# Gate and up of FFN 1 as seven block products instead of eight, with the tokens in two halves

## The chip, the cores and the metric

The kernel runs on all 8 cores of one Trainium2 chip. Its time is the device time of the slowest core in microseconds. A core has TensorE (PE, whose weight loads are shown apart as PEld), VectorE (DVE), ScalarE (ACT), GpSimd (POOL) and SyncE (SP), which here issues nearly all transfers.

## What is computed

One step of a decoder layer: half a SwiGLU FFN (FFN 1), a mixer of two attention branches, half a second SwiGLU FFN, and a last norm. The change is in FFN 1:

```python
def swiglu(x, w_gate, w_up, w_down):
    return (jax.nn.silu(x @ w_gate) * (x @ w_up)) @ w_down
...
    h = x + 0.5 * swiglu(rmsnorm(x, lp['norm_ffn1']), lp['ffn1_w_gate'], lp['ffn1_w_up'], lp['ffn1_w_down'])
    u = rmsnorm(h, lp['norm_mix'])
```

The width is 1024, the hidden width 2816 (22 chunks of 128), and there are 1024 prompt tokens and 8 sample tokens. Everything is fp32.

## The kernel before

Each core computes FFN 1, the keys and the values for all 1024 prompt tokens and its own sample token (1026 columns), and the rest for its own 128 tokens. Activations lie transposed, features on partitions and tokens on columns. In FFN 1 and in the projection that follows it every operand is split into an upper part in fp32r and the lower rest in fp32r, and mm3 forms a product with three matmuls: upper weights by upper and by lower activations (L605, L606), lower weights by upper activations (L607).

The tokens are three tiles of 342 columns (TILES). For a pair of hidden chunks, gate_up computes gate and up of one chunk after the other: for each tile 8 k steps x 3 matmuls into bank t (gate) and bank 3 + t (up). ScalarE takes silu of the gate (L1124), VectorE multiplies (L1465), ScalarE makes the upper part (L1128), VectorE the lower part h_lo (L1467). down() then computes 24 blocks of 6 matmuls, 8 output chunks x 3 tiles, and VectorE adds each block to x (L1472). There are 11 pairs; gate and up of a pair run before the down of the pair ahead of it.

Weights come as units of 128x1024 (512 KB) through two raw buffers into a ring of four. SP loads a unit once the one two places ahead is split. POOL makes both parts of nearly all units (L545, L548). The order on each engine is that of the code; semaphores count up.

At the start, the first gate and up run on raw x times the gains, while VectorE and ScalarE find the norm's factor rstd beside them; it is applied to the results. u is normalized only for the pairs that follow. After FFN 1, 12 projections of 24 matmuls on all tokens (latent, rope key, keys of group 0; c = 0 to 3 for each tile), then the values of group 0 with the activations as the stationary operand and 256 weight columns moving (L735 to L737). Then own tokens alone are treated, with plain fp32 matmuls (L774), fed by ow units of 512 KB in a ring of 15; units 0 to 5 lie where x was, units 6 and 7 where raw was, and the rest wait for the values' end.

## Time and profile before

| | before |
|---|---|
| runs | 1247.9 us median of 3 (1201.43, 1247.9, 1332.3) |
| the profiled execution | 1200.91 us; span of its slowest core 1198.7, spans of all cores 1180.4 to 1198.7 |
| busy of the slowest core | PE 1153.2 (96%), PEld 1111.2, DVE 462.2 (39%), ACT 238.6 (20%), POOL 323.9 (27%) |
| instructions | 18013, of them 7735 matmuls |
| DMA | 115.30 MB, mean 96 GB/s |

Matmuls are pipelined, so the busy time of a group holds overlaps; the price of a matmul is the distance of one start to the next. Idle time of an engine that isn't the bottleneck costs nothing.

### The profile page before, as it was taken

To read this page: it belongs to the slowest core of one execution; us is meant where nothing else is said; L and a number is where in the kernel's file an instruction comes from. 1 tells how busy PE (TensorE), PEld (TensorE's weight loads), DVE (VectorE), ACT (ScalarE), POOL (GpSimd) and SP (SyncE) were. 2 spreads that over 40 slices of the span, in tenths; PEclk is the share of its full clock that TensorE was granted. 3 is DMA by queue.
4 is the path that set the end of the run, shared out by engine and by line. 5 is a ranking of instruction groups with operands and counts; after the bars stand their busy time and mean duration, and the time that the engine had idled before them with its cause. 6 is when DMAs were issued, how large, how long until landed. Compare 5 with 4: busy or idle time off the path is not lost.

```text
span 1198.7 us, 18013 instructions; the slowest of 8 cores (1180.4 to 1198.7 us)
## 1 busy us (share of the span) xinstructions
PE 1153.2 (96%) x7735; PEld 1111.2 (93%) x7735; DVE 462.2 (39%) x876; ACT 238.6 (20%) x505; POOL 323.9 (27%) x187
## 2 busy tenths in 40 slices
PE   4899999999999999999999999999979998999997
PEld 3899999999999999999999999999879755899997
DVE  3785414232241413233141413686414544332211
ACT  4743010000101010000101010553113433220011
POOL 0202442442342342352352352761220001000000
PEclk8999999999999999999999999999989998899999
DMA  9512121121121112113111111114399500088870
GB/s 183 150 42 83 42 70 55 42 65 60 42 63 62 42 60 65 42 59 95 44 54 53 36 53 54 36 36 141 87 274 305 172 1 1 19 289 293 293 266 20
DMA packets 36592, 115.30 MB, mean 96 GB/s; under 512 B 4593, under 2 KB 11281, under 8 KB 36114
## 3 DMA queue, kind: packets, MB, share of 16 engines
q1 hardware_dynamic: 33392, 111.19, 30.5%
q10 hardware_dynamic: 2354, 1.67, 0.5%
q0 software_dynamic: 768, 1.31, 0.5%
q8 instruction: 61, 1.00, 0.4%
q14 instruction: 17, 0.14, 0.0%
HBM read 112.74 MB, written 6.91 MB: 100 GB/s over the span
## 4 chain that ended last, share of the span: by engine, by line
PE 89%; DVE 4%; issue 1%; ACT 1%; DVEq 0%; ACTq 0%
PE ps L605 20%; PE ps L606 20%; PE ps L607 20%; PE ps L774 18%; PE ps L964 1%; PE ps L870 1%; PE ps L931 1%; PE ps L976 1%; DVE xn L1374 1%; PE ps L946 1%; PE ps L735 1%; PE ps L736 1%; PE ps L737 1%; DVE u L412 1%; DVE probs L1715 0%
## 5 line engine op out<-in xcount | busy, mean ns | idle before, releaser
L605 PE MATMUL ps<-u,w_hi 128*128 128x342 f32 x1152 | 372.6, 323 | 16.5 <-DVE u L1363 10.1
L606 PE MATMUL ps<-u,w_hi 128*128 128x342 f32 x1152 | 370.3, 321 | 0.0
L607 PE MATMUL ps<-u,w_lo 128*128 128x342 f32 x1152 | 368.3, 320 | 0.0
L545 POOL TENSOR_TENSOR w_hi<-raw,zero 128x1024 fp32r<-128x1024 f32 x61 | 115.5, 1893 | 453.4 <-PE ps L605 405.3
L605 PEld LDWEIGHTS ps<-u,w_hi 128*128 128x128 f32 x1152 | 218.4, 190 | 20.6 <-DVE w_lo L1357 15.4
L606 PEld LDWEIGHTS ps<-u,w_hi 128*128 128x128 f32 x1152 | 218.7, 190 | 0.7 <-issue 0.2
L607 PEld LDWEIGHTS ps<-u,w_lo 128*128 128x128 f32 x1152 | 219.1, 190 | 0.0
L605 PE MATMUL ps<-h_hi,w_hi 128*128 128x342 f32 x528 | 169.7, 321 | 0.2 <-DVE x L1472 0.2
L1472 DVE SCALAR_TENSOR_TENSOR x<-ps,x 128x342 f32<-128x342 f32 x264 | 133.5, 512 | 92.4 <-PE ps L607 92.4
L606 PE MATMUL ps<-h_lo,w_hi 128*128 128x342 f32 x528 | 168.6, 319 | 0.0
L607 PE MATMUL ps<-h_hi,w_lo 128*128 128x342 f32 x528 | 168.4, 319 | 0.0
L1465 DVE TENSOR_TENSOR h<-ps,silu 128x342 f32<-128x342 f32 x60 | 30.9, 514 | 331.0 <-PE ps L607 331.0
L548 POOL TENSOR_TENSOR w_lo<-raw,w_hi 128x1024 fp32r<-128x1024 f32 x61 | 149.6, 2453 | 4.8
L605 PEld LDWEIGHTS ps<-h_hi,w_hi 128*128 128x128 f32 x528 | 99.6, 189 | 1.5 <-DVE x L1472 1.1
L607 PEld LDWEIGHTS ps<-h_hi,w_lo 128*128 128x128 f32 x528 | 99.7, 189 | 0.0
L606 PEld LDWEIGHTS ps<-h_lo,w_hi 128*128 128x128 f32 x528 | 99.5, 188 | 0.0
L1124 ACT ACTIVATE silu<-ps 128x342 f32<-128x342 f32 x60 | 27.4, 456 | 357.5 <-PE ps L607 357.5
L774 PE MATMUL ps<-u,ow 128*128 128x130 f32 x704 | 79.1, 275 | 0.0
L774 PEld LDWEIGHTS ps<-u,ow 128*128 128x128 f32 x704 | 79.0, 190 | 0.0
L774 PE MATMUL ps<-uo,ow 128*128 128x130 f32 (+1 forms) x512 | 68.1, 293 | 7.5 <-issue 7.5
L774 PEld LDWEIGHTS ps<-uo,ow 128*128 128x128 f32 x512 | 65.1, 196 | 10.0 <-issue 8.1
L1128 ACT ACTIVATE h_hi<-h 128x342 fp32r<-128x342 f32 x60 | 29.5, 491 | 222.8 <-DVE h L1465 222.8
(243 smaller groups left out, 1023.7 us busy)
## 6 DMA issues: line engine op xcount, KB each, us to landing
ow<-in_ostream SPq DMA_DIRECT2D x116, 512.0 KB, 5.3
raw<-in_wstream SPq DMA_DIRECT2D x72, 512.0 KB, 3.7
out_win_out<-in_cache_win SPq DMA_DIRECT2D x23, 178.0 KB, 3.7
x<-in_xT SPq DMA_DIRECT2D x2, 1368.0 KB, 22.9
x<-in_xT SPq DMA_DIRECT2D x4, 342.0 KB, 8.5
out_win_out<-in_cache_win SPq DMA_DIRECT2D x1, 1022.0 KB, 8.7
masks<-in_masks SPq DMA_DIRECT2D x1, 608.0 KB, 16.0
out_yT<-un SPq DMA_DIRECT2D x2, 260.0 KB
```

Source lines behind the costliest of these rows:

```text
L412: V.tensor_tensor(u_lo[:, m, tile(t)], xn[:, e % 3, 0:TILES[t][1]], u_hi[:, m, tile(t)].bitcast(F32), ALU.subtract).then_inc(u_ready, 1)
L545: G.tensor_tensor(w_hi[:, s], raw[:, n % RAW], zero[:].to_broadcast([P, UW]), ALU.add).then_inc(w_hi_done, 1)
L548: G.tensor_tensor(w_lo[:, s], raw[:, n % RAW], w_hi[:, s].bitcast(F32), ALU.subtract).then_inc(split_done, 1)
L605: a = mm(out, wh, xh, start=start, stop=False)
L606: mm(out, wh, xl, start=False, stop=False)
L607: return a, mm(out, wl, xh, start=False, stop=stop)
L735: mm(out, u_hi[:, k, columns], wh, start=k == 0, stop=False)
L774: b = mm(out, ow[unit % OR][:, part], moving, start=i == 0, stop=i == len(tiles) - 1)
L1124: A(silu[:, b, 0:w], ps[:, t, 0:w], ACT.Silu).then_inc(silu_done, 1)
L1128: A(h_hi[:, par, c, tile(t)], h32[:, b, 0:w], ACT.Copy).then_inc(h_hi_done, 1)
L1465: V.tensor_tensor(h32[:, b, 0:w], ps[:, 3 + t, 0:w], silu[:, b, 0:w], ALU.mult).then_inc(h_mul, 1)
L1472: V.scalar_tensor_tensor(x[:, m, tile(t)], ps[:, bank, 0:TILES[t][1]], 0.5, x[:, m, tile(t)], ALU.mult, ALU.add).then_inc(down_evac, 1)
```

## The change

The columns are worked in two halves, 0 to 511 and 512 to 1027 (XW = 1028, the last ones padding), each in two quarters of 256 or 258. The 11 pairs run for the first half (rounds 0 to 10) and then again for the second (rounds 11 to 21). Within a round, gate and up of a pair of chunks are each a 2x2 block product: the weight matrix is split by hidden chunk and by the half of the 1024 inputs (blocks 11, 12, 21, 22, of 128x512), u by input half and token quarter. Seven products of 12 matmuls give the four results, in Winograd's form of Strassen's method:

- weight sums s1 = 21 + 22, s2 = s1 - 11, s4 = 12 - s2, s3 = 11 - 21, formed by POOL in fp32 (combine) in four buffers `made`, for gate and then for up, in each round;
- sums of u blocks T1 to T4, formed by VectorE once per half (make_t), kept in ub beside B11, B21, B22, all with upper and lower part;
- products 11, s1, s2 are accumulated into banks that later products go on in, and ScalarE copies the intermediate ones out (keep_part); VectorE adds what needs a copy (add_up).

Every weight block is now split by ScalarE (upper) and VectorE (lower, prepare), 18 slots of 128x512 in a round, 8 slots ahead, in a ring of 10 slots. Raw blocks pass through 8 buffers of 256 KB; block 22 of the weights and one more block are loaded a second time ("again"), and down blocks follow. Down takes 8 output chunks for both quarters: 12 matmuls and one x add of 2 x 256 columns each, on the bank pairs 4, 6, 2 in turn. Silu, product and h's parts are on pieces of 256 columns.

u is normalized before its first use: the sum of squares of the first 512 columns, root and reciprocal stand ahead of the first product. For the second half, squares are taken in rounds 1 and 2, POOL adds them in rounds 2 and 3, and blocks are normalized by POOL (normalize) and made by ScalarE and VectorE in round 10 and at the start of round 11. The rope tables land behind FFN 1 instead of at the start. ow units 6 and 7 now wait for the end of the values too. Projection and values compute what they did, from units of 128x512.

```diff
-U_FFN = 3 * NF
...
-N_UNIT = U_V + 2
-RING, RAW = 4, 2
+HALVES = [(0, 256), (512, 258)]
...
+RING = 10
+AHEAD = 8
+RAW = 8
...
+ORDER = [("g", "11"), ("g", "12"), ("g", "s1"), ("g", "s2"), ("g", "s4"), ("g", "s3"), ("u", "11"), ("u", "12"),
+         ("g", "22"), ("u", "s1"), ("u", "s2"), ("u", "s4"), ("u", "s3"), ("d", 0, 0), ("d", 1, 0), ("u", "22"),
+         ("d", 0, 1), ("d", 1, 1)]
...
+SLOTS = [(r, *w) for r in range(ROUNDS) for w in ORDER if r > 0 or w[0] != "d"]
...
+def raws():
+    out = []
+    for r in range(ROUNDS + 1):
+        d = [] if r == 0 else [((r, "d", c, half), SLOT[r, "d", c, half]) for half in range(2) for c in range(2)]
+        if r == ROUNDS:
+            out += d
+            continue
+        gu = {x: [((r, x, "11"), SLOT[r, x, "s3"]), ((r, x, "12"), SLOT[r, x, "s4"]),
+                  ((r, x, "21"), SLOT[r, x, "s3"]), ((r, x, "22"), SLOT[r, x, "s1"])] for x in "gu"}
+        again = {x: [((r, x, "again"), SLOT[r, x, "22"])] for x in "gu"}
+        out += gu["g"] + gu["u"] + again["g"] + d[0:2] + again["u"] + d[2:4]
+    out = [(what, n % RAW, last) for n, (what, last) in enumerate(out)]
+    for i in range(12):
...
-            def load_unit(n):
-                if n >= RAW:
-                    sp.wait_ge(split_done, n - RAW + 1)
-                sp.dma_start(raw[:, n % RAW], io["wstream"][n]).then_inc(w_landed[n % RAW], 16)
...
+            def load_raw(k):
+                if RAW_FREED[k] is not None:
+                    sp.wait_ge(split_done, RAW_FREED[k] + 1)
...
-            def split_unit(n):
-                s = n % RING
...
-                    pool.wait_ge(unit_used, n - RING + 1)
-                G.tensor_tensor(w_hi[:, s], raw[:, n % RAW], zero[:].to_broadcast([P, UW]), ALU.add
...
-                pool.wait_ge(w_hi_done, n + 1)
-                G.tensor_tensor(w_lo[:, s], raw[:, n % RAW], w_hi[:, s].bitcast(F32), ALU.subtract
...
+            def combine(r, x_name, b):
+                a11, a12, a21, a22 = (raw[RAW_BUFFER[RAW_AT[r, x_name, c]]][:] for c in ("11", "12", "21", "22"))
...
+                before = (r, "g", b) if x_name == "u" else (r - 1, "u", b)
+                if before in SLOT:
+                    pool.wait_ge(split_done, SLOT[before] + 1)
+                if b == "s1":
+                    for c in ("11", "12", "21", "22"):
+                        landed_raw(pool, RAW_AT[r, x_name, c])
+                    G.tensor_tensor(made[:, i], a21, a22, ALU.add).then_inc(combined, 1)
...
+                    pool.wait_ge(combined, made_at(r, x_name, "s1"))
+                    G.tensor_tensor(made[:, i], s1, a11, ALU.subtract).then_inc(combined, 1)
...
+                    pool.wait_ge(combined, made_at(r, x_name, "s2"))
+                    G.tensor_tensor(made[:, i], a12, s2, ALU.subtract).then_inc(combined, 1)
...
+                    G.tensor_tensor(made[:, i], a11, a21, ALU.subtract).then_inc(combined, 1)
...
+            for r in range(ROUNDS):
+                for x_name in "gu":
+                    for b in ("s1", "s2", "s4", "s3"):
+                        combine(r, x_name, b)
...
+                    if (r, x_name) == (NPAIR - 1, "g"):
+                        pool.wait_ge(in_r_done, 6)
+                        normalize(0, b12, HALVES[1][1])
+                    if (r, x_name) == (NPAIR - 1, "u"):
+                        normalize(1, ubf[:, B11, 1], 0)
+                        normalize(2, ubf[:, B21, 1], 0)
+                    if (r, x_name) == (NPAIR, "g"):
+                        normalize(3, ubf[:, B22, 1], HALVES[1][1])
...
-            def gate_up(f, n, s, normed, after):
-                pe.wait_ge(split_done, n + 2)
-                for t in range(NT):
...
-                        for k in range(KD):
...
+            def product_of(r, x, b):
+                n, block = SLOT[r, x, b], BLOCKS.index(b)
...
+                if b == "12":
+                    if r == 1:
+                        pe.wait_ge(summed, 1 if gate else 4)
+                    elif r > 1:
+                        pe.wait_ge(down_evac, down_at(r - 1, 6))
...
+                if b == "s2":
+                    pe.wait_ge(kept, k0 + 1)
+                if b == "s4":
+                    pe.wait_ge(kept, k0 + 2)
+                if b == "s3":
+                    pe.wait_ge(kept, k0 + 3)
+                if b == "22":
+                    pe.wait_ge(summed, k0 + 3)
+                bank = {"12": 4, "s1": 2, "s4": 2}.get(b, 0) + (0 if gate else 1)
+                half = r // NPAIR
+                w, s = HALVES[half][1], n % RING
...
+                for k in range(4):
...
+                    kc = slice(k * P, (k + 1) * P)
+                    _, last = mm3(ps[:, bank, 0:w], wr[:, s, 0, kc], wr[:, s, 1, kc], ub[:, block, 0, k, 0:w],
+                                  ub[:, block, 1, k, 0:w], first and k == 0, k == 3,
+                                  b != "12")
+                last.then_inc(prod_done, 1)
...
-            def down(p, par, n, s):
-                pe.wait_ge(split_done, n + 2)
-                pe.wait_ge(h_ready, 6 * p + 6)
-                for m in range(KD):
...
-                            pe.wait_ge(down_evac, 24 * p + (j - 1))
-                        down_block(par, s, j, m, t, DOWN_BANK[j % 4])
...
+            def down(r, half):
+                pe.wait_ge(split_done, SLOT[r, "d", 1, half] + 1)
+                if half == 0:
+                    pe.wait_ge(h_ready, 4 * r)
+                for m in range(4 * half, 4 * half + 4):
+                    if m == 0:
...
+                    else:
+                        pe.wait_ge(down_evac, down_at(r, m - 3))
+                    for q in range(2):
+                        b = down_block(r, m, q, DOWN_BANK[m] + q)
+                    b.then_inc(down_ready, 1)
...
+            def keep_part(r, i):
+                bank, dst = ((0, 0), (2, 2), (0, 1), (1, 4), (3, 6), (1, 5))[i]
+                x_name, b = ("g", "u")[i // 3], ("11", "s1", "s2")[i % 3]
+                w = half_width(r)
+                act.wait_ge(prod_done, PROD[r, x_name, b])
...
+                A(sums[:, dst, 0:w], ps[:, bank, 0:w], ACT.Copy).then_inc(kept, 1)
...
+            def add_up(r, i):
+                x_name, b = ("g", "u")[i // 3], ("12", "s4", "s3")[i % 3]
...
+                dve.wait_ge(prod_done, PROD[r, x_name, b])
+                dve.wait_ge(kept, 6 * r + 3 * (i // 3) + (1, 3, 2)[i % 3])
+                V.tensor_tensor(sums[:, which, 0:w], ps[:, bank, 0:w], sums[:, which, 0:w], ALU.add
+                                ).then_inc(summed, 1)
...
-            dve.sem_inc(down_evac, 2)
-            split_lower(0)
-            for t in range(2):
-                raw_lower(0, t)
-                for n in ((1,), (2, 3))[t]:
-                    split_lower(n)
-                for m in range(KD):
-                    add_square(dve, V, 0, t, m)
-            first_hidden()
-            for p in range(NPAIR - 1):
-                hidden(2 * p + 2, 0, 1 - p % 2)
-                hidden(2 * p + 3, 1, 1 - p % 2)
-                for j in range(NT * KD):
-                    add_down_block(p, j, j // NT, j % NT, DOWN_BANK[j % 4])
...
+            def hidden_lower(r, i):
+                (c, q), w = HIDDEN[i], half_width(r)
+                dve.wait_ge(h_hi_done, 4 * r + i + 1)
+                V.tensor_tensor(hid[:, r % 2, 1, c, q, 0:w], sums[:, H_PART[i], 0:w],
+                                hid[:, r % 2, 0, c, q, 0:w].bitcast(F32), ALU.subtract).then_inc(h_ready, 1)
...
+            def add_down(r, m):
+                c, w = HALVES[(r - 1) // NPAIR]
+                dve.wait_ge(down_ready, down_at(r, m))
+                xs = x[:, m, c:c + 2 * w].rearrange("p (q c) -> p q c", q=2)
+                V.scalar_tensor_tensor(xs, ps[:, DOWN_BANK[m]:DOWN_BANK[m] + 2, 0:w], 0.5, xs, ALU.mult, ALU.add
+                                       ).then_inc(down_evac, 1)
...
+            prepare(0)
+            prepare(1)
+            dve.wait_ge(in_std_done, 1)
+            V.reciprocal(rstd[:, 0:256], rstd[:, 0:256]).then_inc(in_r_done, 1)
+            dve.wait_ge(in_r_done, 1)
+            for block in (B11, B21):
+                home = ubf[:, T4 if block == B11 else T3, 1]
+                k0 = 4 * block
+                normalize(home, k0, 0, 0)
+                normalize(home, k0 + 1, 1, 0)
...
+            V.reciprocal(rstd[:, 256:512], rstd[:, 256:512]).then_inc(in_r_done, 1)
+            dve.wait_ge(in_r_done, 2)
+            for k in range(4):
+                normalize(b12, k, k, 256)
+            make_t(0, T1)
+            prepare(2)
+            block_lower(0, T1)
+            for k in range(4):
...
+            for n in range(P_SLOT - 4):
+                r, what = SLOTS[n][0], SLOTS[n][1:]
+                if what == ("g", "12"):
+                    add_up(r, 0)
+                elif what == ("g", "s4"):
...
+                elif what == ("d", 0, 0):
+                    hidden_lower(r, 2)
+                    add_down(r, 0)
+                    add_down(r, 1)
+                elif what == ("d", 1, 0):
...
+                prepare(n + AHEAD)
...
+                if r == NPAIR - 1:
+                    if what == ("u", "s4"):
+                        make_t(1, T1)
+                    elif what == ("u", "s3"):
+                        block_lower(1, B11)
+                        block_lower(1, T1)
```

Two places show the order. The first is VectorE around the down pass. Before, in the middle of a pair, the last product and lower part of h and then 24 x adds (ps is PSUM, x the residual):

```order
L1465 TENSOR_TENSOR h_57<-ps,silu 128x342 [waits h_ready,silu_done,up_ready]
L1467 TENSOR_TENSOR h_lo<-h_57,h_hi 128x342 [waits h_hi_done]
L1472 SCALAR_TENSOR_TENSOR x<-ps,x 128x342 [waits down_ready] x24
```

Now, from product ("u", "s3") of a round on (sums holds gate and up pieces, hid the parts of h, wr the ring of split weights):

```order
L1679 TENSOR_TENSOR sums<-ps,sums 128x256 [waits kept,prod_done]
L1688 TENSOR_TENSOR sums<-sums 128x256 [waits summed,silu_done]
L1698 TENSOR_TENSOR hid<-sums,hid 128x256 [waits h_hi_done]
L1613 TENSOR_TENSOR wr<-made,wr 128x512 [waits w_hi_done]
L1698 TENSOR_TENSOR hid<-sums,hid 128x256 [waits h_hi_done]
L1706 SCALAR_TENSOR_TENSOR x<-ps,x 128x512 [waits down_ready] x2
L1613 TENSOR_TENSOR wr<-made,wr 128x512 [waits w_hi_done]
L1706 SCALAR_TENSOR_TENSOR x<-ps,x 128x512 [waits down_ready]
L1613 TENSOR_TENSOR wr<-made,wr 128x512 [waits w_hi_done]
L1706 SCALAR_TENSOR_TENSOR x<-ps,x 128x512 [waits down_ready]
L1692 TENSOR_TENSOR sums<-ps,sums 128x256 [waits prod_done,silu_done]
L1613 TENSOR_TENSOR wr<-made,wr 128x512 [waits w_hi_done]
```

Between the sums of the last up product and the first x add there now stand a product, two lower parts and a weight split, and weight splits from `made`, which POOL waits for, stand between the x adds.

The second place is POOL in FFN 1. Before, it split units whenever a ring slot came free:

```order
L548 TENSOR_TENSOR w_lo<-raw,w_hi 128x1024 [waits w_hi_done]
L545 TENSOR_TENSOR w_hi<-raw,zero 128x1024 [waits unit_used,w_landed0]
L548 TENSOR_TENSOR w_lo<-raw,w_hi 128x1024 [waits w_hi_done]
L545 TENSOR_TENSOR w_hi<-raw,zero 128x1024 [waits unit_used,w_landed1]
L548 TENSOR_TENSOR w_lo<-raw,w_hi 128x1024 [waits w_hi_done]
```

Now it forms the four sums of gate and the four of up (raw_58 and so on are raw buffers; the first row of each four waits for four landed blocks):

```order
L645 TENSOR_TENSOR made<-raw_58,raw_59 128x512 [waits raw_landed2,raw_landed1,raw_landed3,raw_landed0,split_done]
L648 TENSOR_TENSOR made<-made,raw_56 128x512 [waits combined,split_done]
L651 TENSOR_TENSOR made<-raw_57,made 128x512 [waits combined,split_done]
L653 TENSOR_TENSOR made<-raw_56,raw_58 128x512 [waits split_done]
L645 TENSOR_TENSOR made<-raw_60,raw_61 128x512 [waits raw_landed4,raw_landed3,raw_landed5,raw_landed2,split_done]
L648 TENSOR_TENSOR made<-made,raw_58 128x512 [waits combined,split_done]
L651 TENSOR_TENSOR made<-raw_59,made 128x512 [waits combined,split_done]
L653 TENSOR_TENSOR made<-raw_58,raw_60 128x512 [waits split_done]
```

The splits have left POOL, and each of its operations now waits for a split by VectorE.

## Rows read from the trace of the kernel before

**Rows 1.** The page's head.
```profile
span 1198.7 us, 18013 instructions; the slowest of 8 cores (1180.4 to 1198.7 us)
```

**Rows 2.** Windows, whole kernel: busy time of each engine, clock, DMA share, GB/s.
```profile
core 5: us, PE busy (x) PEld busy (x) DVE busy (x) ACT busy (x) POOL busy (x), PEclk, DMA share, GB/s
...
20.00:40.00 20.00, 13.29 (x57) 12.56 (x58) 11.98 (x20) 10.85 (x20) 0.00 (x0) 0.75 1.01 185
...
80.00:100.00 20.00, 19.13 (x110) 16.96 (x110) 18.84 (x39) 11.18 (x22) 0.00 (x0) 1.00 0.07 18
100.00:200.00 100.00, 100.00 (x639) 100.00 (x638) 33.49 (x56) 9.86 (x21) 43.35 (x20) 1.00 0.21 64
200.00:300.00 100.00, 100.00 (x640) 100.00 (x639) 30.69 (x55) 7.59 (x16) 34.51 (x16) 1.00 0.18 57
```

**Rows 3.** The page's groups: count, busy us, mean ns; PEld is the weight load.
```profile
L605 PE MATMUL ps<-u,w_hi 128*128 128x342 f32 x1152 | 372.6, 323 | 16.5 <-DVE u L1363 10.1
...
L605 PEld LDWEIGHTS ps<-u,w_hi 128*128 128x128 f32 x1152 | 218.4, 190 | 20.6 <-DVE w_lo L1357 15.4
...
L605 PE MATMUL ps<-h_hi,w_hi 128*128 128x342 f32 x528 | 169.7, 321 | 0.2 <-DVE x L1472 0.2
```

**Rows 4.** Timeline of TensorE where FFN 1 ends and the projection ends.
```profile
779.37 0.32 PE L605 MATMUL ps<-u,w_hi 128*128 128x342 f32 x1
...
826.34 0.27 PE L727 MATMUL ps<-ones,rstd 1*128 1x1 f32 x1
```

**Rows 5.** Timeline of ScalarE: second and last of the four first x chunks, made into u.
```profile
10.15 1.05 ACT L1062 ACTIVATE u<-x,gains 128x342 fp32r<-128x342 f32 x2 [1.35 <-DMA x<-in_xT]
...
13.31 1.05 ACT L1062 ACTIVATE u<-x,gains 128x342 fp32r<-128x342 f32 x2 [0.59 <-DMA x<-in_xT]
```

**Rows 6.** Timeline of TensorE in the value projection (start us, us, ...).
```profile
832.09 0.28 PE L735 MATMUL ps<-w_hi,u 128*128 128x256 f32 x1
...
835.28 0.28 PE L735 MATMUL ps<-w_hi,u 128*128 128x256 f32 x1
```

**Rows 7.** Groups of VectorE (by form): count, busy us, mean ns, idle before.
```profile
L1472 DVE SCALAR_TENSOR_TENSOR x<-ps,x 128x342 f32<-128x342 f32 x264 | 133.5, 512 | 92.4 <-PE ps L607 92.4
...
L1467 DVE TENSOR_TENSOR h_lo<-h,h_hi 128x342 fp32r<-128x342 f32 x60 | 56.3, 939 | 33.4 <-ACT h_hi L1128 33.4
...
L1351 DVE RECIPROCAL rstd<-rstd 128x342 f32<-128x342 f32 x6 | 13.7, 2286 | 0.1
```

**Rows 8.** Groups of ScalarE (by form).
```profile
L1128 ACT ACTIVATE h_hi<-h 128x342 fp32r<-128x342 f32 x60 | 29.5, 491 | 222.8 <-DVE h L1465 222.8
...
L1057 ACT ACTIVATE w_hi<-raw 128x1024 fp32r<-128x1024 f32 x11 | 11.1, 1047 | 5.7 <-DMA raw<-in_wstream 5.2 <-issue 0.5
```

**Rows 9.** Timeline of VectorE around three h_lo operations.
```profile
304.84 1.46 DVE L1467 TENSOR_TENSOR h_lo<-h,h_hi 128x342 fp32r<-128x342 f32 x1 [0.56 <-ACT h_hi L1128]
...
312.39 0.87 DVE L1467 TENSOR_TENSOR h_lo<-h,h_hi 128x342 fp32r<-128x342 f32 x1 [0.56 <-ACT h_hi L1128]
...
319.93 0.52 DVE L1467 TENSOR_TENSOR h_lo<-h,h_hi 128x342 fp32r<-128x342 f32 x1 [0.56 <-ACT h_hi L1128]
```

**Rows 10.** Timeline of POOL over the same stretch.
```profile
304.03 1.90 POOL L545 TENSOR_TENSOR w_hi<-raw,zero 128x1024 fp32r<-128x1024 f32 x1 [13.86 <-PE ps L605]
...
310.49 2.40 POOL L548 TENSOR_TENSOR w_lo<-raw,w_hi 128x1024 fp32r<-128x1024 f32 x1
```

**Rows 11.** Timelines of VectorE and POOL near 780 us, both busy.
```profile
780.00 4.49 DVE L1363 SCALAR_TENSOR_TENSOR u<-x,gains,u 128x342 fp32r<-128x342 f32 x4
...
779.04 0.79 POOL L407 TENSOR_TENSOR acc_down<-sq 128x342 f32<-128x342 f32 x1
779.98 7.04 POOL L407 TENSOR_TENSOR acc_down<-acc_down,sq 128x342 f32<-128x342 f32 x6
```

**Rows 12.** The page's DMA issues: count, KB each, median us to landing.
```profile
ow<-in_ostream SPq DMA_DIRECT2D x116, 512.0 KB, 5.3
raw<-in_wstream SPq DMA_DIRECT2D x72, 512.0 KB, 3.7
...
x<-in_xT SPq DMA_DIRECT2D x4, 342.0 KB, 8.5
```

1038 lines of the change are left out of this document (620 added, 418 removed).

## The prediction

> **What bounds the kernel now.** I read the windows first. From 100 to 760 us TensorE has no idle time at a granted clock of 1.00, while POOL is busy 34.5 to 43.4% and the DMA share is 0.2 [rows 2]. That stretch is FFN 1. Its matmuls are 4752: of each of the L605 to L607 groups 1056 of the 1152 for gate and up (the other 96 are the projection's) and 528 for down [rows 3]. 640 in 100 us is 156.3 ns each, so 742.6 us; the first projection matmul starts at 779.37 [rows 4]. The other 36.8 us are the price of the start (the last x chunk of the first tile has landed at 13.3 us [rows 5], and the counts before 100 us are low [rows 2]). The projection runs from 779.4 to 826.3 [rows 4], 288 matmuls at the same pace with three sums of squares, and everything behind it is untouched by the change: 372 us of the span of 1198.7 [rows 1]. So TensorE's column count decides FFN 1, and what feeds it costs nothing yet. The reader should see that the busy time of a group (323 ns a matmul) is not its price: the matmuls overlap, and the pitch of their starts is.
>
> **What the change removes.** Seven products for eight in gate and up: per round 84 + 84 matmuls, plus 96 for down, 264; 22 rounds make 5808. They stream 256 columns (258 in the second half) instead of 342. The nearest row is the value projection, the same fp32r arithmetic with 256 columns and a fresh 128x128 weight load each: starts at 832.09 and, 27 matmuls later, 835.28, so 118.1 ns [rows 6]. That agrees with 156.3 x 256/342 = 117.0. At 118.1 and 119.0: 2904 x 0.1181 + 2904 x 0.1190 = 688.5 us. **Gain 54.1 us** (at most 60 by the 117.0). A product is 12 matmuls, 1.42 us; a round 31.2 us; half a down pass (four output blocks) 5.67 us.
>
> **What it adds per round.** DVE: a 342-column operation takes 0.51 us [rows 7]; 0.37 of it is the streaming (below), and operations that follow each other overlap by some 0.07. So 256 columns cost 0.35 and 512 cost 0.61. 18 lower parts of weights (512), 8 adds of down blocks (two banks of 256), and 14 short ones (six sums, four products, four lower halves of h): 26 x 0.61 + 14 x 0.35 = 20.8 us of 31.2. ACT: 1024 elements 1.05, 342 elements 0.49 [rows 8], so 512 cost 0.63: 18 x 0.63 + 14 x 0.42 = 17.2. POOL: eight sums of 512; the two-input operation takes 2.40 for 1024 [rows 10], so 1.2 each, 9.6 us. SP: 14 loads of 256 KB in 31.2 us, 118 KB a us (118 GB/s), where now 512 KB land in 3.7 us [rows 12]; the lead of a load over its first reader is two items or more (about 3 us), except for the fourth gate block (below).
>
> None of these sums exceeds a round. But two of the engines exclude each other. DVE's h_lo (two operands in SBUF) takes 0.52 us when POOL rests, and 1.46 and 0.87 when a POOL operation is running: it ends 0.37 us after POOL's 304.03 + 1.90 and 310.49 + 2.40 [rows 9, 10]. The x adds with one operand in PSUM keep 0.51 [rows 7]. With both engines busy they alternate: 4 DVE operations in 4.49 us beside 6 of POOL in 7.04 [rows 11], 1.12 to 1.17 a pair, 0.79 + 0.37. So I charge a full POOL operation for each DVE operation with two SBUF operands that meets one. The Trainium skill says the same in "SBUF — State Buffer", Who interferes with whom: a DVE instruction with two SBUF inputs and a GpSimd instruction that reads SBUF take one lock, and the loser blocks. By that rule and by these rows the trace agrees; if the ports were free of each other, the stall worked out next would be nil. Even with every meeting charged, DVE has 20.8 + 9.6 = 30.4 us: it fits by 0.8 us on average, so it is the order within a round that decides.
>
> **A round by hand** (0 is its start, products end each 1.42 us later). The fourth gate block of the next round may load only when the weights of slot ("d", 0, 0) are split, at about 9.5. A load of 256 KB takes about 3 us (half of 512 KB's transfer off the 3.7), so POOL starts its four gate sums at 12.6. DVE now alternates with them through the up products: the hand run has it at 17.7 for work ready at 14.2, at 19.7 for the second hidden product, 21.4 for the lower part of the third, 22.3 for hidden_lower(2) and 22.95 for add_down(0). TensorE ends u s3 at 18.4 and three down blocks at 22.65, and the fourth block needs the bank that add_down(0) empties. **Stall 0.3 to 0.4 us**; 1.2 more if POOL's first up sum, released just before, gets in ahead. Squares in rounds 13 to 20 add a POOL operation of 0.8. What is queued behind that wait is the rest of the down pass; who waits behind DVE is also the split of the next weights, but eight slots ahead, so it is hidden. The other tight place, block 7 on the bank that add_down(4) empties, comes out level. I take 0.6 a round, 20 rounds: **12 us back** (bounds 0 and 1.6 a round, 0 and 32). Rounds 2 and 3 carry the second half's squares and four reciprocals of 129 columns (2.29 us for 342 [rows 7], so 0.9 each): **2 us**.
>
> **The start.** TensorE can't begin on raw x any more: all of 512 columns must be in (2 MB and some weights, 0.9 MB more than has landed by 13.3 us; two chunks of 342 KB took the 3.16 us from 10.15 to 13.31, 0.22 MB/us [rows 5, 12]; so 17.5), squared, summed, rooted (19.9 to 20.3), and inverted (256 columns, 1.7 us): 22.0. Then DVE alone normalizes 16 pieces (0.4 each), makes four T blocks and lowers them (1024 columns, 1.15 each), with eight weight splits and four POOL sums (4 x 1.2) between. By hand g s1 starts near 36, g s2 near 43, g s3 near 48, the T4 block is ready at 51, and add_up(2), which g 22 needs, comes at 56. Eight products are 11.3 us, so the start costs 44.7 where it cost 36.8: **8 us back** (bounds 3 and 16).
>
> **The switch of halves** (round 10). Four POOL multiplications of 4 x 258 (2.4 each) stand in POOL's queue ahead of the next round's gate sums; DVE gets four T blocks and seven lower parts more, 12.7 us. By hand add_down(0) of round 10 comes at 31 instead of 23: 8.5 stall; one more at block 6 and at g 12, and 2 us in round 9 where POOL's first multiplication meets hidden_lower(2): **14 us back** (bounds 6 and 20).
>
> **The end.** Raw and lower parts of u start behind the last adds as before; ow units 6 and 7 now load after the values instead of before. Two units are 3.6 us of a queue that has slack until unit 8: **1 us back** (0 to 4).
>
> Sum: 54 - 12 - 2 - 8 - 14 - 1 = 17 us. Against the profiled execution's 1200.9 us: **1184**. Own range 1166 to 1204. That execution lies at the lowest of the three runs shown, 1201.4; their median of 1247.9 lies 47 us above, and the same ratio (0.986) would be 1230 there.
>
> **Rivals.**
> (a) The meetings fall into idle time: add_down(0) comes by 22.6 and the switch costs its lower bound. For it: a stall of only 0.3 us in the hand run, and 8.5 us in which DVE has nothing to do in a round. Against it: POOL is released by DVE's own splits, so it always starts where DVE is at work. 54 - 2 - 2 - 6 - 8 = 36: 1165.
> (b) Slower: the alternation reaches the down pass with two or three POOL operations still open, because the fourth gate block lands 2 us later (loads wait in SP's order, and a load in a filled queue took 5.3 us [rows 12]) and the up sums are released on top. It decides once add_down(0) comes after 25.5: 3 us a round, 20 rounds, 60; with the start 10 and the switch 18, 54 - 60 - 30 = -36: 1237. The Trainium skill warns of this in "Perfetto Trace Analysis", Optimizing Scalar/DVE Operations: GPSIMD and DVE share an SBUF read port, so moving work from one to the other might not help.
> (c) The change doesn't shorten the stream: a weight load of 190 ns, as the load rows have it [rows 3], would limit the shorter matmuls. Against it stands the 118.1 ns with the same loads [rows 6]. At an unchanged 156.3 ns: 5808 x 0.1563 = 908, +165 us: 1366.
>
> **Chances.** Forecast 0.45, (a) 0.30, (b) 0.18, (c) 0.01, the rest spread between. Faster by over 2% (about what a measurement of this kernel can tell from no change) is under 1177: (a) and a sixth of the forecast's case, 0.38. Slower by over 2% is over 1225: most of (b), and (c), 0.17. Within, 0.45. The range reaches into (a) and to near the end of (b): 1160 to 1232.
>
> **What would show it.** Right: TensorE's starts 118 ns apart; 264 matmuls per 31.5 to 32.5 us; a wait of the fourth down block for the x add once a round, under 1.5 us; h and weight lower parts of 512 columns with a mean near 1.2 instead of 0.69; POOL near 10 us a round; first projection matmul near 763. Wrong: no PE wait in the rounds (then (a)), or waits for wr splits, or a round above 34 us (then (b)); starts over 125 ns apart (then (c)); a start over 55 or under 40 us, a switch under 5.

## Result and profile after

The changed kernel takes 1261.9 us, the median of 4 runs (1259.5 to 1283.0). The kernel before, run beside it, has 1224.8 (1201.4 to 1332.3); the ratio is 1.0515 [1.0487, 1.0544]: 5% slower, where 1184 was forecast. In some executions of any kernel the cores of one die, or of both, hold a lower clock for long stretches and take some per cent longer: the ratio, the rows and the figures of rounds below come from executions and cores without that, and a time called "not compared" is that of a kernel which had no undisturbed execution, or hardly one. Rows are from core 5 unless it says otherwise.

| | before | after |
|---|---|---|
| profiled execution | 1200.9 us | 1263.0 us |
| span of the slowest core | 1198.7 | 1261.2 |
| PE, DVE, ACT, POOL busy | 96, 39, 20, 27% | 90, 64, 40, 26% |
| first matmul of the projection | 779.37 | 841.81 |
| from there to the end | 419.3 | 419.4 |

So all of the loss lies in FFN 1. From the page of after (head, chain by engine, groups, DMA issues; answers to [rows 1, 3, 7, 12]):

```profile
span 1261.2 us, 22466 instructions; the slowest of 8 cores (1235.9 to 1261.2 us)
...
PE 72%; DVE 18%; issue 4%; DMA 2%; ACT 2%; SPq 1%; POOL 1%; DVEq 0%; ACTq 0%; POOLq 0%
...
L750 PE MATMUL ps<-ub,wr 128*128 128x256 f32 (+1 forms) x1232 | 355.6, 289 | 50.9 <-ACT sums L1277 21.5
...
L750 PE MATMUL ps<-hid,wr 128*128 128x256 f32 (+1 forms) x704 | 204.2, 290 | 45.2 <-DVE x L1706 44.5
...
L1613 DVE TENSOR_TENSOR wr<-raw,wr 128x512 fp32r<-128x512 f32 x232 | 186.4, 812 | 42.2 <-ACT wr L1220 39.1
...
L645 POOL TENSOR_TENSOR made<-raw,raw 128x512 f32<-128x512 f32 x44 | 65.6, 1491 | 373.1 <-DMA raw<-in_wstream 354.8
L1613 DVE TENSOR_TENSOR wr<-made,wr 128x512 fp32r<-128x512 f32 x176 | 151.4, 861 | 17.3 <-ACT wr L1220 17.2
...
L1706 DVE SCALAR_TENSOR_TENSOR x<-ps,x 128x512 f32<-128x512 f32 (+1 forms) x168 | 112.3, 683 | 17.6 <-PE ps L752 15.9
...
raw<-in_wstream SPq DMA_DIRECT2D x320, 256.0 KB, 4.2
```

TensorE does less but stands still: 50.9 us ahead of the first matmuls of gate and up products and 45.2 us ahead of down matmuls, nearly all of the latter behind L1706, the x add. More than half of the former lies in round 0. DVE holds 18% of the chain that ended last, where before it held 4% (by the page of before):

```profile
PE 89%; DVE 4%; issue 1%; ACT 1%; DVEq 0%; ACTq 0%
```

A lower part of 512 columns (L1613) takes 0.81 and 0.86 us on the mean. The windows, which answer to [rows 2]:

```profile
core 5: us, PE busy (x) PEld busy (x) DVE busy (x) ACT busy (x) POOL busy (x), PEclk, DMA share, GB/s
...
40.00:60.00 20.00, 6.06 (x27) 5.04 (x26) 19.03 (x26) 7.75 (x12) 3.45 (x2) 0.59 0.00 0
...
100.00:200.00 100.00, 87.89 (x716) 86.75 (x715) 79.46 (x114) 48.93 (x98) 43.43 (x31) 0.98 0.38 110
200.00:300.00 100.00, 92.00 (x746) 91.38 (x745) 74.25 (x112) 44.08 (x92) 29.07 (x21) 0.97 0.42 121
...
262.00:265.00 3.00, 0.61 (x3) 0.61 (x4) 3.00 (x5) 0.14 (x1) 2.23 (x2) 0.81 0.00 0
264.00:267.00 3.00, 2.61 (x12) 2.61 (x13) 3.00 (x5) 0.00 (x0) 2.15 (x2) 0.50 0.02 5
265.00:268.00 3.00, 3.00 (x18) 3.00 (x18) 3.00 (x4) 0.63 (x1) 1.76 (x2) 0.62 0.02 5
```

Here 100 us hold 716 and 746 matmuls where 843 would fit, and the clock isn't 1.00 throughout. In round 5 TensorE stands still from about 261.5 to 264.4 and then runs for some 3 us at the lower of the clock's two levels, 1.2 instead of 2.4 GHz: the window 264 to 267 lies wholly in it (0.50), the windows beside it (0.81, 0.62) in part, and 265 to 268 hold 18 matmuls instead of 25. TensorE around that wait, and at the end of FFN 1 (answers to [rows 4, 6]):

```profile
start us, us, engine line op out<-in xcount [idle before <-releaser]
...
261.06 0.28 PE L751 MATMUL ps<-hid,wr 128*128 128x256 f32 x1
261.18 0.28 PE L752 MATMUL ps<-hid,wr 128*128 128x256 f32 x1
264.39 0.58 PE L750 MATMUL ps<-hid,wr 128*128 128x256 f32 x1 [2.94 <-DVE x L1706]
...
841.69 0.28 PE L752 MATMUL ps<-hid,wr 128*128 128x258 f32 x1
841.81 0.32 PE L750 MATMUL ps<-u,wr 128*128 128x342 f32 x1
```

Starts in a running stretch are 118 to 120 ns apart, as forecast. The wait of 2.94 us is the one for the x add, before the fourth down block. Who kept DVE? POOL and DVE in the same round, which began at 238.4:

```profile
256.74 1.52 POOL L645 TENSOR_TENSOR made<-raw,raw 128x512 f32<-128x512 f32 x1 [21.51 <-DMA raw<-in_wstream]
...
261.37 1.48 POOL L653 TENSOR_TENSOR made<-raw,raw 128x512 f32<-128x512 f32 x1
...
247.56 0.68 DVE L1613 TENSOR_TENSOR wr<-raw,wr 128x512 fp32r<-128x512 f32 x1
...
254.14 0.69 DVE L1613 TENSOR_TENSOR wr<-raw,wr 128x512 fp32r<-128x512 f32 x1 [0.61 <-ACT wr L1220]
...
257.01 1.80 DVE L1613 TENSOR_TENSOR wr<-raw,wr 128x512 fp32r<-128x512 f32 x1
258.74 0.41 DVE L1679 TENSOR_TENSOR sums<-ps,sums 128x256 f32<-128x256 f32 x1
259.25 1.00 DVE L1688 TENSOR_TENSOR sums<-sums 128x256 f32<-128x256 f32 x1
260.17 1.52 DVE L1698 TENSOR_TENSOR hid<-sums,hid 128x256 fp32r<-128x256 f32 x1
261.62 1.78 DVE L1613 TENSOR_TENSOR wr<-made,wr 128x512 fp32r<-128x512 f32 x1
...
263.66 1.27 DVE L1706 SCALAR_TENSOR_TENSOR x<-ps,x 128x512 f32<-128x512 f32 x2
```

POOL starts its gate sums at 256.74, 18.3 us into the round, and from that moment each of DVE's operations on two SBUF operands grows: the split at 254.14 took 0.69, the ones at 257.01 and 261.62 take 1.80 and 1.78, the hidden product 1.00 instead of 0.43, its lower part 1.52 instead of 0.42. The adds with a PSUM operand (258.74, 263.66) don't. DVE hardly pauses from 257.01 to there, so it isn't waiting for a late sum: its own operations last longer. The x add comes at 263.66, so the fourth down block starts at 264.39. SP's queue tells why POOL starts so late:

```profile
246.82 3.90 SPq L565 DMA_DIRECT2D raw<-in_wstream  x7
```

Seven raw loads leave one behind the other once the split of slot u s3 frees the first of them, and the fourth gate block is the sixth. Its own buffer is free at 248.24, when slot d 0 0 is split (the row at 247.56), but its load is issued at 249.82 and lands 6.8 us later, behind the others.

The same for all of FFN 1: DVE's and ACT's operations between 100 and 820 us, worked out from the trace's starts and ends, parted by whether a POOL operation overlaps them (count, mean ns):

```
                               alone        beside POOL
DVE wr lower part, from made   100: 685      61: 1123
DVE wr lower part, from raw    167: 687      43: 1345
DVE hid lower part              41: 417      42:  976
DVE sums<-sums (product)        24: 427      39:  895
DVE x<-ps,x                     57: 688     107:  679
DVE sums<-ps,sums               89: 425      36:  418
ACT wr upper part, from raw    153: 622      57:  619
```

Operations that read two SBUF operands lose 0.44 to 0.66 us when they meet POOL; those with one in PSUM, and ACT's, lose nothing.

The start (answers to [rows 5]): chain of waits, and POOL.

```profile
20.03 11.67 DMA page_idx<-in_page_rows
...
32.40 1.27 POOL made L645
...
33.69 0.63 ACT wr L1220
...
31.88 0.26 POOL L683 TENSOR_SCALAR page_idx<-page_idx 128x16 int32<-128x16 int32 x1 [30.95 <-DMA page_idx<-in_page_rows]
```

The page numbers' two small operations stand first in POOL's queue and wait for a transfer issued at 20.03 behind 2 MB of x. POOL's first sum comes at 32.40, ACT's queue stands at its upper part (33.69), and the first product starts at 35.4.

### The profile page after: what moved, and what is told of

It is laid out like the page before. It is cut to its first block, busy times and chain, and to the rows that moved or that the text cites. A ratio compares the mean times of both kernels' runs of the same rounds, so it can differ in the third digit from the quotient of the medians.

```text
span 1261.2 us, 22466 instructions; the slowest of 8 cores (1235.9 to 1261.2 us)
## 1 busy us (share of the span) xinstructions
PE 1133.5 (90%) x8805; PEld 1080.1 (86%) x8805; DVE 807.7 (64%) x1318; ACT 500.8 (40%) x1057; POOL 328.7 (26%) x245
## 4 chain that ended last, share of the span: by engine, by line
PE 72%; DVE 18%; issue 4%; DMA 2%; ACT 2%; SPq 1%; POOL 1%; DVEq 0%; ACTq 0%; POOLq 0%
PE ps L944 17%; PE ps L750 15%; PE ps L752 15%; PE ps L751 15%; DVE wr L1613 6%; DVE hid L1698 2%; DVE sums L1688 2%; DVE x L1706 2%; DVE sums L1679 1%; DMA raw<-in_wstream 1%; PE ps L1134 1%; PE ps L1040 1%; DMA page_idx<-in_page_rows 1%; PE ps L1146 1%; PE ps L1101 1%
## 5 line engine op out<-in xcount | busy, mean ns | idle before, releaser
L750 PE MATMUL ps<-ub,wr 128*128 128x256 f32 (+1 forms) x1232 | 355.6, 289 | 50.9 <-ACT sums L1277 21.5
L751 PE MATMUL ps<-ub,wr 128*128 128x256 f32 (+1 forms) x1232 | 353.4, 287 | 0.0
L752 PE MATMUL ps<-ub,wr 128*128 128x256 f32 (+1 forms) x1232 | 353.2, 287 | 0.0
L750 PEld LDWEIGHTS ps<-ub,wr 128*128 128x128 f32 x1232 | 239.0, 194 | 55.0 <-issue 24.6
L750 PE MATMUL ps<-hid,wr 128*128 128x256 f32 (+1 forms) x704 | 204.2, 290 | 45.2 <-DVE x L1706 44.5
L751 PEld LDWEIGHTS ps<-ub,wr 128*128 128x128 f32 x1232 | 239.1, 194 | 0.0
L752 PEld LDWEIGHTS ps<-ub,wr 128*128 128x128 f32 x1232 | 238.8, 194 | 0.0
L1613 DVE TENSOR_TENSOR wr<-raw,wr 128x512 fp32r<-128x512 f32 x232 | 186.4, 812 | 42.2 <-ACT wr L1220 39.1
L751 PE MATMUL ps<-hid,wr 128*128 128x256 f32 (+1 forms) x704 | 201.0, 286 | 0.0
L752 PE MATMUL ps<-hid,wr 128*128 128x256 f32 (+1 forms) x704 | 200.9, 285 | 0.0
L750 PEld LDWEIGHTS ps<-hid,wr 128*128 128x128 f32 x704 | 135.6, 193 | 52.2 <-DVE x L1706 48.8
L1220 ACT ACTIVATE wr<-raw 128x512 fp32r<-128x512 f32 x232 | 141.7, 621 | 83.4 <-PE ps L752 68.2
L645 POOL TENSOR_TENSOR made<-raw,raw 128x512 f32<-128x512 f32 x44 | 65.6, 1491 | 373.1 <-DMA raw<-in_wstream 354.8
L1613 DVE TENSOR_TENSOR wr<-made,wr 128x512 fp32r<-128x512 f32 x176 | 151.4, 861 | 17.3 <-ACT wr L1220 17.2
L1220 ACT ACTIVATE wr<-made 128x512 fp32r<-128x512 f32 x176 | 108.4, 623 | 86.1 <-PE ps L752 59.4
L752 PEld LDWEIGHTS ps<-hid,wr 128*128 128x128 f32 x704 | 135.8, 193 | 0.0
L751 PEld LDWEIGHTS ps<-hid,wr 128*128 128x128 f32 x704 | 135.7, 193 | 0.0
L1706 DVE SCALAR_TENSOR_TENSOR x<-ps,x 128x512 f32<-128x512 f32 (+1 forms) x168 | 112.3, 683 | 17.6 <-PE ps L752 15.9
```

The costliest lines, as they stand in the source:

```text
L645: G.tensor_tensor(made[:, i], a21, a22, ALU.add).then_inc(combined, 1)
L750: a = mm(out, wh, xh, start=start, stop=False, skip_group_check=resumed)
L751: mm(out, wh, xl, start=False, stop=False, skip_group_check=resumed)
L752: return a, mm(out, wl, xh, start=False, stop=stop, skip_group_check=resumed)
L1220: A(wr[:, n % RING, 0], weights_in(n), ACT.Copy).then_inc(w_hi_done, 1)
L1613: V.tensor_tensor(wr[:, n % RING, 1], weights_in(n), wr[:, n % RING, 0].bitcast(F32), ALU.subtract).then_inc(split_done, 1)
```

## Experiments

Figures of the rounds are means over the cores, worked out from the starts of the 5808 matmuls of FFN 1; "wait" is the gap before the fourth down block. Most of these kernels ran once, and the time of a single execution hangs on its slowest core, so "FFN 1" names the mean end of the last down matmul as well: 837.6 us in the changed kernel.

**The start's index operations.**
```diff
-            pool.wait_ge(pages_landed, 32)
-            G.tensor_scalar(page_idx[:, 2], page_idx[:, 0], P, None, ALU.mult)...
+            (both operations behind the loop over the rounds)
```


> The changed kernel with one edit: POOL's two operations on the page numbers, which at the start wait for a transfer issued behind 2 MB of x, stand behind all sums of weight blocks. Theory: POOL's first sum then starts when the four gate blocks have landed (about 15 us) instead of 32.4, ACT's queue no longer stands at slot g s1, the first product starts near 23.5 instead of 35.4, and the whole start gets about 12 us shorter: 1261 - 12 = 1249 us, the rounds unchanged (37 to 35 us in rounds 1 to 6, wait of the fourth down block 2.7 us). Rival: the start is bound by DVE's blocks and ACT's queue anyway, the first products start earlier but the sixth to eighth don't: 1257 to 1262 us.

Measured 1247.7 us, 15 less than the profiled 1263.0; FFN 1 ends at 825.3, 12 earlier. The first product starts at 24.0 instead of 34.6, and the rounds stay as they were. Round 0 takes 53.7 us (56.1 before the edit) for 19.8 us of matmuls. The theory holds; all further kernels have this edit and are compared with 1247.7 and 825.3.

**POOL's sums made short.** All eight sums of a round, of which one is shown, are formed for 8 of 512 columns; the rest is left out, so the outputs are not those of the layer.
```diff
-                    G.tensor_tensor(made[:, i], a21, a22, ALU.add).then_inc(combined, 1)
+                    G.tensor_tensor(made[:, i, 0:8], a21[:, 0:8], a22[:, 0:8], ALU.add).then_inc(combined, 1)
```


> As x1_idx_later, and POOL's eight sums of weight blocks a round are formed for 8 of 512 columns only (the rest of the sums is left out, made is set to zero at the start), with all waits, loads, splits and products as they are. Theory of the alternation (POOL and DVE exclude each other where both read SBUF with two operands): DVE's 512-column lower parts go from a mean of 0.81/0.86 us to 0.65 to 0.7, the wait of the fourth down block (2.7 us in the first half's rounds) falls under 0.3, rounds last 31.5 to 32.3 us: 1195 us in all. Rival (DVE has too much work of its own, or the late landing of the fourth gate block holds the round up by itself): waits over 1 us a round stay, rounds of 34 us and more, 1230 us and more.

Measured 1189.7 us, 58 less; FFN 1 ends at 764.6. A window, two groups of DVE and the group of down matmuls (core 5):

```profile
200.00:300.00 100.00, 100.00 (x843) 100.00 (x842) 69.64 (x126) 49.35 (x104) 6.45 (x24) 1.00 0.43 121
...
L1614 DVE TENSOR_TENSOR wr<-raw,wr 128x512 fp32r<-128x512 f32 x232 | 161.7, 705 | 44.0 <-ACT wr L1221 40.9
L1614 DVE TENSOR_TENSOR wr<-made,wr 128x512 fp32r<-128x512 f32 x176 | 125.6, 714 | 16.1 <-ACT wr L1221 15.9
...
L751 PE MATMUL ps<-hid,wr 128*128 128x256 f32 (+1 forms) x704 | 199.3, 283 | 7.9 <-DVE x L1707 7.2 <-DVE x L1716 0.5
```

The lower parts are back at 0.705 and 0.714, TensorE is full (843 matmuls in 100 us at 1.00), its wait ahead of down matmuls falls from 45.2 to 7.9 us (in round 1 and the switch, nearly all of it), although POOL starts its gate sums at 17.8 us of rounds 4 to 8, where the changed kernel has 17.3. A late landing alone does nothing; it takes a full sum beside DVE.

**The window copies.**
```diff
-                if k >= 0 and rest == 4 and k < N2:
-                    shift_window(2, k * ROWS2, ROWS2)
+                (all copies behind the loads of raw blocks)
```


> As x1_idx_later, and the 25 copies of the cache windows (DRAM to DRAM, each issued between the loads of weight blocks in the first half's rounds) are issued only behind FFN 1. Theory (the copy in the queue makes the first half's fourth gate block land later, so its rounds wait 2.7 us where the second half's wait 0.6 to 1.2): the wait of the fourth down block falls to about 1.2 us in rounds 1 to 9 and the rounds from 36 to 33 us: 1249 - 22 = 1227 us. Rival (the difference between the halves is not the copies but the clock or the width of 256 against 258): rounds 1 to 9 within 0.5 us of x1_idx_later's, 1249 us.

Measured 1249.5 us on the slowest core, FFN 1 at 816.4: 9 us less on the mean where 22 were expected. The wait in rounds 4 to 8 goes from 2.0 to 1.8 us, not to 1.2, so the copies aren't what makes the fourth gate block late. Round 14, which has the one copy of 1 MB, profits most: 33.0 us instead of 36.1.

**The x add first.**
```diff
                     hidden_lower(r, 1)
+                    if r > 0:
+                        add_down(r, 0)
...
                     hidden_lower(r, 2)
-                    add_down(r, 0)
```


> As x1_idx_later, and in DVE's order the add of the first down block (on whose bank the fourth down block waits) stands one product earlier, ahead of the split of a weight slot and of hidden_lower(2). Theory (what counts is how much alternating work stands ahead of this add when POOL's sums begin late): one or two 512-column splits of 1.2 to 1.8 us fewer ahead of it, the wait falls from 2.7 to about 1 us and the clock no longer drops behind it: 1249 - 25 = 1224 us. Rival: the add must wait for the down block itself (ready at 18.4 + 1.4 us of the round), so DVE stands still there and the delay goes to hidden_lower(2) and the splits behind: waits of the down pass move one block on, rounds within 0.5 us of x1_idx_later's.

Measured 1237.8 us, FFN 1 at 814.0: 10 to 11 less, between the two. The wait falls from 2.0 to 0.7 us in rounds 4 to 8, but 0.3 and 0.6 us come up at the seventh and eighth block (core 5): the rounds gain 1.1 us. DVE is behind by an amount, and order only chooses who waits for it.

**DVE forms the sums.** POOL's function as it stands, called by DVE one slot behind each split. Two things change with it: splits stand 6 slots ahead instead of 8, and a raw buffer that a sum reads last is freed by that sum, no longer by the split of the sum:
```diff
-AHEAD = 8
+AHEAD = 6
...
-                    sp.wait_ge(split_done, RAW_FREED[k] + 1)
+                    sp.wait_ge(combined, made_at(*what[0:2], b))
...
                 prepare(n + AHEAD)
+                if SLOTS[n + AHEAD + 1][-1] in ("s1", "s2", "s4", "s3"):
+                    combine(*SLOTS[n + AHEAD + 1])
```


> As x1_idx_later, but the same eight sums of weight blocks a round are formed whole by DVE itself, each just behind a split; POOL has none. To give them room the splits stand 6 slots ahead instead of 8, and a raw buffer whose last reader is a sum is freed by the sum. Theory (the loss is the mutual exclusion of POOL and DVE, not the amount of work): DVE's own durations sum to 34 x 0.69 + 14 x 0.42 = 29.3 us a round, less 0.07 for each pair that follows closely, some 27 of 31.4, so rounds last 31.5 to 32.5 us and no wait is above 0.5 us; the start and the switch of halves lose the lock too: about 1185 us. Rival (taking the sums off DVE was right, and DVE with all of them is the bound): waits of 1.5 us and more a round for x adds or splits, rounds of 34 us, 1240 us.

Measured 1219.2 us, FFN 1 at 797.5: 28 less, where 62 less were expected. Rounds of 32.2 us in rounds 4 to 8 and 32.4 in 12 to 20, with no wait for an x add; what is left is 0.6 us for ACT's copy before the twelfth product. DVE has 83 us of work in 100 (core 5):

```profile
200.00:300.00 100.00, 98.57 (x824) 97.95 (x823) 83.33 (x152) 47.19 (x99) 0.00 (x0) 1.00 0.45 121
```

The 28 us aren't all the price of the mutual exclusion, since the release of the buffers changed too: with that release alone and the sums still on POOL, FFN 1 ends at 802.9 (the experiment with eight buffers below), so moving the sums (with splits 6 slots ahead) is worth 5 us. The same work on one engine does slightly better than on two that exclude each other. The switch costs more here (rounds 10 and 11: 86.4 us, with POOL's sums 82.6), since DVE has that work too. A variant with another order in the start:
```diff
             block_upper(0, T1)
             split_upper(5)
+            keep_part(0, 0)
             block_upper(0, T2)
+            keep_part(0, 1)
```


> As x5_dve_sums, and at the start ACT's copies out of PSUM for the first gate products stand between the upper parts of the activation blocks instead of behind them and three weight slots, and the block T4, which only the ninth product reads, gets its parts last. Theory: TensorE's wait of 12 to 14 us for ACT behind the third product shrinks to 5 to 6 us: 8 us less than x5_dve_sums. Rival: DVE's blocks are the bound at the start in any order (24 us of DVE work between the second and the ninth product), the wait moves to the sixth and ninth product: under 3 us less than x5_dve_sums.

measured 1238.4 us (not compared); its round 0 lasts 45.6 us against 44.9. The rival is right: the wait behind the third product halved (6.7 to 3.3 us), and 5 us came up behind the eighth.

**When the sums start.** Two more raw buffers, in the place of a table that is loaded later, and raw buffers freed by the sum that reads them last:
```diff
-RAW = 8
+RAW = 10
...
-                    sp.wait_ge(split_done, RAW_FREED[k] + 1)
+                    sp.wait_ge(combined, made_at(*what[0:2], b))
```


> As x1_idx_later with POOL's sums, but two more raw buffers (in the place of a table of angles, which is loaded later) and raw buffers freed by the sums that read them last, so that the fourth gate block of the next round can be loaded some 8 to 10 us earlier. Theory of the late landing (the lock does harm only because POOL's gate sums fall into the down pass): it lands before 9 us of the round instead of 18.4, POOL's gate sums are done before the down pass, the wait of the fourth down block falls under 0.5 us, rounds last 32 us: 1205 us. Rival (every sum of POOL costs DVE 0.4 to 0.5 us wherever it stands, and DVE has under 1 us to spare): waits move to other blocks, rounds of 33 us and more, 1235 us.

Measured 1202.7 us (the two other executions 1225.2 and 1226.5), FFN 1 at 783.0: 42 to 45 less. POOL starts its gate sums at 219.63, 6.5 us into the round, and in rounds 4 to 8 no wait is left (core 5):

```profile
219.63 1.31 POOL L654 TENSOR_TENSOR made<-raw,raw 128x512 f32<-128x512 f32 x1 [9.40 <-DMA raw<-in_wstream]
...
200.00:300.00 100.00, 100.00 (x843) 100.00 (x842) 78.63 (x132) 47.42 (x101) 37.22 (x26) 1.00 0.44 133
```

DVE's lower parts aren't quicker: 0.840 and 0.854 us on the mean, as slow as in the changed kernel. The meetings were moved into time that DVE has to spare, not removed. Is it the time of the sums or the quieter loads? The same kernel, with POOL held back:
```diff
                 if b == "s1":
+                    if x_name == "g" and r > 1:
+                        pool.wait_ge(prod_done, PROD[r - 1, "u", "s4"])
```


> As x7_ten_raws (all loads as early as there), but from round 2 on POOL's first gate sum waits for TensorE's us4 product of the round before (17 us of the round), so the four gate sums and the up sums behind them meet DVE around the down pass, where the changed kernel had them. Theory (what costs is when POOL's sums meet DVE's two-operand work, not the loads as such): the wait of the fourth down block comes back with 2 to 4 us a round, rounds last 34 to 36 us, 1201 + 20 x 3 = 1260 us. Rival (x7_ten_raws gained by quieter loads and more buffers, the time of the sums doesn't matter): rounds stay within 0.7 us of 31.5, 1201 to 1215 us.

The same with an earlier release:
```diff
-                        pool.wait_ge(prod_done, PROD[r - 1, "u", "s4"])
+                        pool.wait_ge(prod_done, PROD[r - 1, "g", "22"])
```


> As x10_sums_held, but POOL's first gate sum is released by the end of the ninth product (12.8 us of the round) instead of the twelfth (17.1 us): this is the 12.6 us that the prediction assumed, so it asks whether the round worked was right apart from its start time. Hand run: a wait of the fourth down block of 0.3 to 0.4 us, at most 1.6, rounds of 32 us, 1201 + 21 x 0.5 = 1212 us. Rival (the alternation was itself costed too low, and lateness only adds to it): a wait of 2 us and more as in x10_sums_held, rounds near 34 us, 1250 us.

And eight buffers, nothing held, only the other release of raw buffers:
```diff
-                    sp.wait_ge(split_done, RAW_FREED[k] + 1)
+                    sp.wait_ge(combined, made_at(*what[0:2], b))
```


> As x1_idx_later (eight raw buffers, all other loads as there), with one edit: a raw buffer whose last reader is one of POOL's sums is freed by that sum and no longer by the split of the sum that comes one to two us later, and the four raws behind it in SP's order no longer stand in one batch. Theory (by the runs with held sums, a start of POOL's gate sums at 12.8 us costs 0.6 us a round, at 17.1 us 2.3 us): the fourth gate block's buffer is free when slot d 0 0 is split (9 us of the round), it lands at 12 to 14 us, the wait of the fourth down block falls to 0.5 to 1 us, rounds of 32 to 33 us, 1247 - 25 = 1222 us. Rival (only more buffers help, since the fourth gate block's buffer waits for the same split as before): it is issued at 11 us and lands at 18 us as in the changed kernel, 1247 us.

POOL's first gate sum of round 5 and the fourth down block of that round, held to the twelfth product (the round began at 223.44) and held to the ninth (211.92):

```profile
240.90 1.32 POOL L656 TENSOR_TENSOR made<-raw,raw 128x512 f32<-128x512 f32 x1 [20.37 <-PE ps L763]
...
248.70 0.38 PE L761 MATMUL ps<-hid,wr 128*128 128x256 f32 x1 [2.23 <-DVE x L1717]
```

```profile
225.10 1.54 POOL L656 TENSOR_TENSOR made<-raw,raw 128x512 f32<-128x512 f32 x1 [15.34 <-PE ps L763]
...
235.47 0.39 PE L761 MATMUL ps<-hid,wr 128*128 128x256 f32 x1 [0.51 <-DVE x L1717]
```

Together (means of rounds 4 to 8, and of 12 to 20 without 14):

```
                             gate sums start    wait, us     round, us
                              us of the round   4-8  12-20   4-8   12-20
ten buffers                     7.5     6.9     0.0   0.0    31.6  31.8
ten, held to product 9         13.2    13.3     0.6   0.6    32.2  32.3
eight, freed by the sum        12.7    12.8     1.2   1.0    32.7  32.8
changed kernel                 17.3    16.1     2.0   1.3    34.0  33.2
ten, held to product 12        17.4    17.6     2.3   2.4    34.3  34.5
```

Holding the sums to 17.4 us brings the whole loss back though the fourth gate block lands early (7.8 us into round 5): 1253.8 us, FFN 1 at 833.5. At 13.2 us, near what the prediction assumed, the wait is 0.6 us; freeing the buffers by the sum alone, with eight of them, gives 1.0 to 1.2 at about the same start (FFN 1 at 794.7 and 802.9; the times, 1287.9 and 1244.4 us, are not compared). Why eight buffers wait twice as long from nearly the same start isn't shown, and the start of the sums doesn't set the wait alone. The release alone gives 22 of the 42 us that ten buffers give.

**The gains put together.** Ten buffers, the second half's squares, adds and reciprocals one or two a round in rounds 1 to 9, ACT's first copies between the blocks of the start, and in the switch two lower parts behind the first x adds:
```diff
-                if r in (1, 2) and what in SQUARES_AT:
-                    second_square(4 * (r - 1) + SQUARES_AT.index(what))
+                if r in range(1, KD) and what == ("u", "s1"):
+                    second_square(r)
```


> As x7_ten_raws with four edits of order: at the start ACT's first copies out of PSUM and DVE's first three adds stand between the activation blocks; the second half's squares, their adds on POOL and the four reciprocals stand one or two a round in rounds 1 to 9 instead of in rounds 1 to 3; in the switch of halves two lower parts stand behind the first two x adds of the down pass. By the trace of x7_ten_raws: start 24 + 49 becomes 23 + 42 (7 us), rounds 1 to 3 lose 2 + 6 + 3 us and would lose 2 (9 us), the switch loses 14 and would lose 10 (4 us): 1201 - 20 = 1181 us, 0.983 of the kernel before. Rival: DVE's work is the bound at the start and at the switch in any order, only the spreading pays: 1193 us, no change that can be measured.

Measured 1197.6 us (median of 10) against 1201.7 (13 runs): ratio 0.9959 [0.9942, 0.9977]. That is 0.4% below the kernel before where 1.7% was expected, and too little to call the kernel faster: a difference under 2% counts as none. The projection starts at 777.13:

```profile
777.01 0.29 PE L757 MATMUL ps<-hid,wr 128*128 128x258 f32 x1
777.13 0.32 PE L755 MATMUL ps<-u,wr 128*128 128x342 f32 x1
```

Only the spreading paid: rounds 1 to 9 last 287.9 us, where the kernel with ten buffers had 296.2. Round 0 went from 49.6 to 48.7 us, rounds 10 and 11 from 79.9 to 81.0. One more try at round 0, with the switch as before:
```diff
                 prepare(n + AHEAD)
+                if (r, *what) == (0, "g", "s2"):
+                    add_up(0, 3)
+                    hidden(0, 0)
```


> As x9_composite, with the switch of halves in its first order, and in round 0 the add and the first hidden product that ACT's queue stands at are put ahead of four splits of DVE. By x9_composite's trace (a wait of 6.5 us before the twelfth product in round 0, behind DVE's four splits of 1.8 us beside POOL): the wait falls to 1 to 2 us, round 0 from 48.8 to 44 us, 1197 - 5 = 1192 us, ratio 0.992. Rival (DVE's sum of work decides in the start): the wait moves to the last products, 1196 us, 0.996.

Measured 1257.4 us beside 1248.2 for the kernel before (not compared). Round 0 lasts 48.7 us, as before: the wait before the twelfth product fell from 6.5 to 2.0 us, and the one before the last rose from 1.3 to 4.8. The rival is right here too.

## Why the prediction was wrong, point by point

First product to first projection matmul, by the prediction's own terms (core 5; measured lengths from the starts of the matmuls):

```
                                   forecast   measured
start, to the end of round 0         64.5       92.5
rounds 1 to 9                       290.0      317.8
rounds 10, 11 (the switch)           75.2       81.6
rounds 12 to 21                     320.2      335.5
last down                            11.4       14.3
first projection matmul             761        842
```

**The columns: right.** The pitch is 118 ns (256 columns) and 119 to 120 (258): a round without waits lasts 31.4 and 31.7 us, which the short sums and the ten buffers show. The 54 us are there. Rival (c) is out, and so is (a), by the waits.

**The step that failed: where the fourth gate block lands.** It was taken as issued at 9.5 us of the round and landed 3 us later, the 3.7 us of a 512 KB load less half of its transfer. Its buffer was free at 9.8, as forecast, but it stood in SP's queue as the sixth of seven loads; it was issued at 11.4 and landed after 6.8: POOL began at 18.3 us instead of 12.6. A landing time read from a median doesn't hold for a load in a filled queue; the prediction had the 5.3 us row for that and used it only in rival (b). By hand from 12.6 us the wait was 0.3 to 0.4 us, and 0.6 was taken; the run held to 13.2 us measured 0.6, the one with eight buffers and 12.7 us 1.0 to 1.2. So the round was worked nearly rightly from a wrong start. Instead of 12 us for the rounds' waits (bounds 0 and 32), rounds 1 to 9 alone lost 28.5 us in waits, and rounds 1 to 9 and 12 to 21 together last 58 us longer than their columns.

**The alternation: right in kind.** Two-operand operations of DVE and POOL exclude each other, PSUM operands are exempt. Its row of the expectations was off: a mean of 1.2 us was expected for the lower parts and 0.81 and 0.86 came, since only 28% of them (104 of 371 between 100 and 820 us) meet a POOL operation; those that do take 1.12 to 1.35. POOL's sum was taken as 1.2 us and is 1.26 at the least, 1.4 to 1.55 on the mean. The Trainium skill's rule in "SBUF — State Buffer", Who interferes with whom (one lock for a DVE instruction with two SBUF inputs and a GpSimd instruction that reads SBUF) agrees with both columns of the table above.

**Rival (b) is what happened,** in its first half: it asked for an x add later than 25.5 us (in round 5 it starts at 263.66 - 238.4 = 25.3) and priced 3 us a round; measured are 2.7 to 3.1 us in rounds 1 to 6, 0.6 to 1.7 in most others. Its 60 us for the rounds compare with the 58 measured. It gave 1237, with a start of 10; a start of 36 is what lifts the kernel above it. It assumed a landing 2 us late where it was nearly 6, so its price was partly lucky. Its two conditions, SP's order and a filled queue, stood in the code and in [rows 12], and only the landing was never worked through. The warning in the Trainium skill, "Perfetto Trace Analysis", Optimizing Scalar/DVE Operations, that moving DVE's work to GpSimd may not help, is borne out in part: with the same release of buffers FFN 1 ends 5 us earlier with the sums on DVE (797.5) than on POOL (802.9), but with ten buffers it ends at 783.0 with the sums on POOL.

**Not priced: the clock behind a wait.** After the wait at 261.5 the granted clock is 0.50, the 1.2 GHz level, for the window 264 to 267. In rounds 1 to 9 the time between waits is 289.3 us where 9 x 31.4 would be 282.6: 6.7 us on top of the waits. In rounds 7 to 9, with waits of 1.2 to 1.7 us, hardly any matmul is slow; it is rounds 3 to 6, with waits near 3 us, that hold most of the 6.7, though not every such wait does it: round 2, with one of 2.7 us, has next to none.

**The start: 28 us too low,** 36 instead of 8 (bounds 3 and 16). 12 to 13 are the index operations at the head of POOL's queue, overlooked: they stand ahead of POOL's first sum, and the transfer they wait for is issued behind all of x. 9 more are POOL's full sums: with them round 0 ends at 77.7 us (24.0 + 53.7), with the short ones at 68.2, and three of the big lower parts take 1.9 to 2.3 us beside them instead of 1.2. The 68.2 lie 4 us above the forecast 64.5. In the three kernels with another order in the start the waits moved and round 0 stayed within 1 us, so DVE's sum of work is what the orders tried could not shorten.

**The switch: too low, inside its bounds of 6 and 20.** 14 us were forecast, 2 of them in round 9; rounds 10 and 11 alone lose 19. The fourth block's wait of 6.5 us was forecast as 8.5. **The end:** 1 us forecast, none measured (419.3 and 419.4). The last down pass lost 3 us more than its columns, unpriced.

## What to carry to other kernels

Work a round by hand from the queue that feeds it: when a buffer is freed, by whom, in which batch the load leaves, and when it lands behind the others; the median from issue to landing was 4.2 us here, and the load that was waited for took 6.8. An engine pair that excludes each other is harmless as long as the meetings fall where the other has slack: early data (two more buffers, freed by their last reader) gave back 42 us of FFN 1, where sums of hardly any length, which no real kernel can have, gave 61. And when a change takes columns off the bounding engine and adds work to two idle ones, count their meetings, and look at the head of every queue at the start for a small operation that waits for a late transfer.

## What the runs showed of the hardware that was not expected

A POOL sum over 8 columns instead of 512 takes 0.20 us instead of 1.26, and the DVE operations beside it keep their 0.7 us.
